# A mixer's output projection in two halves: squares ahead of the next stage's weight roundings, one low part behind the first half's evictions

## What was changed

On ScalarE, `mout0`'s evictions start at once: squares 0 and 1, then the rounding of the last `mout1` unit, then squares 2 and 3; the dummy Sqrt that loads the function table comes before the wait for the last `ACC` instead of after it. On VectorE the low part of that last `mout1` unit moves from before `mout0`'s evictions to behind them. In `mout1` ScalarE squares a chunk before it rounds the `up2` unit that belongs to the same turn, not after. VectorE's low parts of `up2` units 2 and 3, which were made at chunks 3 and 5 of the residual update, are now made in `mout1`'s walk (unit 2, after chunk 2's eviction) and at chunk 4 of the update (unit 3). TensorE's program is the same.

```diff
-            def act(self, eng, it, u):
+            def act(self, eng, it, u, mid=None):
                 st, T = self.st, self.st.T
                 for g in range(self.G):
                     if st.unit_of[g] == u:
+                        if mid and g == 2:
+                            mid()
                         group_done(eng, st, it, g)
...
                 hi(22)
-                hi(23)
...
                 lo(22)
-                lo(23)
                 eng.wait_ge(*A.past("og15"))
...
         c_mout1 = NormedSteps(mout1, "g3", 1.0, 4)
+        c_mout1.order = {"act": [(0, c_mout1.act), "split"], "dve": [(0, c_mout1.dve), "split"], "pool": ["split"]
+                         + [(0, c_mout1.pool)]}
...
             if kind == "dve":
                 c_mout0.before(eng)
                 c_mout0.dve(eng, 0, 3)
+                split_lo(eng, mout1, 0, 3)
                 c_mout0.dv.wait(eng, 0, "acc3")
             if kind == "act":
-                c_mout0.act(eng, 0, 3)
+                c_mout0.act(eng, 0, 3, lambda: split_hi(eng, mout1, 0, 3))
+                warm(eng, ACT.Sqrt)
                 c_mout0.dv.wait(eng, 0, "acc3")
-                warm(eng, ACT.Sqrt)
-            normed(mout1, c_mout1, a3, n4, {3: [2], 5: [3]})
+            normed(mout1, c_mout1, a3, n4, {4: [3]})
```

## The program it belongs to

```python
def rmsnorm(x, g):
    y = x * lax.rsqrt(jnp.mean(x * x, axis=-1, keepdims=True) + EPS)
    return y * g

y = from_blocks(hs) * jax.nn.sigmoid(og)            # the mLSTM mixer's heads
y = y @ a_w_out                                     # 1024 x 1024: mout0 and mout1
h = h + rmsnorm(y, gn[3])
h = h + 0.5 * rmsnorm(swiglu(rmsnorm(h, gn[4]), ffn_w_in[1], ffn_w_out[1]), gn[5])   # up2, down2
```

## Baseline

| what | value |
|---|---|
| time, median of 3 runs | 1259.97 us (1258.79 to 1260.63) |
| profiled execution's own time | 1258.97 us |
| span of the profiled execution | 1257.2 us |
| TensorE busy | 1239.2 us, 99% of the span |
| VectorE busy | 888.0 us, 71% |
| ScalarE busy | 762.9 us, 61% |
| GpSimd busy | 279.2 us, 22% |
| share of the chain that ended last | PE 92%, DVE 4%, ACT 2%, issue 1% |
| TensorE busy from 336.5 to 341.4 us | 3.30 of 4.90 us |
| TensorE busy from 341.4 to 353.0 us | 11.03 of 11.60 us |
| granted TensorE clock in both stretches | 1.00 |

### Its profile

How to read it: one execution, slowest core, us unless ns; L and a number is a source line. 1 busy time by engine, 2 the same in 40 slices (tenths; PEclk the granted TensorE clock), 3 DMA queues, 4 the chain that set the end, 5 groups by cost and what they waited for, 6 DMA issues and landing times.

```text
span 1257.2 us, 28670 instructions
## 1 busy us (share of the span) xinstructions
PE 1239.2 (99%) x10528; PEld 1213.8 (97%) x10528; DVE 888.0 (71%) x1627; ACT 762.9 (61%) x1284; POOL 279.2 (22%) x240
## 2 busy tenths in 40 slices
PE   9999999999999999999999999999999999999997
PEld 9999999998999999999999989999999989999997
DVE  6766556887787765587796557777766797877654
ACT  6544444598564445468876676666665576766642
POOL 0000000010000000028875320344530131444400
PEclk9999999999999999999999999999999999999999
DMA  7655465464356656646647134865577525665473
GB/s 248 203 170 176 138 173 180 146 193 133 103 175 203 186 155 186 209 131 217 187 155 207 56 102 144 226 196 185 162 204 205 168 69 168 185 190 184 134 205 104
DMA packets 89164, 212.53 MB, mean 169 GB/s; under 512 B 19509, under 2 KB 35701, under 8 KB 88960
## 3 DMA queue, kind: packets, MB, share of 16 engines
q1 hardware_dynamic: 86608, 204.32, 52.6%
q0 software_dynamic: 1632, 6.46, 2.1%
q10 hardware_dynamic: 848, 0.72, 0.2%
HBM read 208.41 MB, written 3.06 MB: 168 GB/s over the span
## 4 chain that ended last, share of the span: by engine, by line
PE 92%; DVE 4%; ACT 2%; issue 1%; DVEq 0%; ACTq 0%
PE bank L624 21%; PE bank L626 21%; PE bank L625 21%; PE bank L3077 3%; PE bank L3078 3%; PE bank L3079 3%; PE bank L1725 1%; PE bank L3212 1%; PE bank L1727 1%; PE bank L1726 1%; DVE wl L479 1%; PE bank L3730 1%; PE bank L3732 1%; PE bank L3731 1%; PE bank L583 1%
## 5 line engine op out<-in xcount | busy, mean ns | idle before, releaser
L474 ACT ACTIVATE wh<-raw 128x1024 fp32r<-128x1024 f32 (+2 forms) x418 | 402.0, 969 | 333.3 <-PE bank L626 288.8
L479 DVE TENSOR_TENSOR wl<-raw,wh 128x1024 fp32r<-128x1024 f32 (+3 forms) x348 | 380.4, 1097 | 139.8 <-ACT wh L474 139.0
L624 PE MATMUL bank<-XH,wh 128*128 128x256 f32 (+1 forms) x1432 | 406.5, 284 | 1.3 <-DVE XL L1064 1.2
L626 PE MATMUL bank<-XH,wl 128*128 128x256 f32 (+1 forms) x1432 | 405.9, 283 | 0.0
L625 PE MATMUL bank<-XL,wh 128*128 128x256 f32 (+1 forms) x1432 | 405.6, 283 | 0.0
L624 PEld LDWEIGHTS bank<-XH,wh 128*128 128x128 f32 x1432 | 270.6, 189 | 2.2 <-DVE XL L1064 1.4
L626 PEld LDWEIGHTS bank<-XH,wl 128*128 128x128 f32 x1432 | 271.0, 189 | 0.0
L625 PEld LDWEIGHTS bank<-XL,wh 128*128 128x128 f32 x1432 | 269.5, 188 | 0.0
L479 POOL TENSOR_TENSOR wl<-raw,wh 128x1024 fp32r<-128x1024 f32 x70 | 168.9, 2421 | 268.0 <-ACT wh L474 267.8
L624 PE MATMUL bank<-AH,wh 128*128 128x256 f32 (+1 forms) x704 | 198.9, 283 | 0.0
L626 PE MATMUL bank<-AH,wl 128*128 128x256 f32 (+1 forms) x704 | 198.7, 282 | 0.0
(11 more groups left out here) (401 smaller groups left out, 2274.6 us busy)
## 6 DMA issues: line engine op xcount, KB each, us to landing
raw<-in_w_up SPq DMA_DIRECT2D x170, 512.0 KB, 4.4
raw<-in_w_down SPq DMA_DIRECT2D x64, 384.0 KB, 3.4
raw<-in_w_down SPq DMA_DIRECT2D x64, 320.0 KB, 3.2
raw<-in_w_gvz SPq DMA_DIRECT2D x32, 512.0 KB, 4.5
raw<-in_w_gout SPq DMA_DIRECT2D x16, 512.0 KB, 4.6
raw<-in_w_gqk SPq DMA_DIRECT2D x12, 512.0 KB, 4.0
raw<-in_w_mv SPq DMA_DIRECT2D x8, 512.0 KB, 4.6
raw<-in_w_mqk SPq DMA_DIRECT2D x8, 512.0 KB, 5.0
```

The costliest lines, as they stand in the source:

```text
L474: eng.activation(WH[s][:, 0:n, :], raw[s][:, 0:n, :], ACT.Copy).then_inc(s_hi[s], 1)
L479: eng.tensor_tensor(WL[s][:, 0:n, :], raw[s][:, 0:n, :], WH[s][:, 0:n, :].bitcast(F32), ALU.subtract).then_inc(s_lo[s], 1)
L624: eng.matmul(out, WH[s][:, i, :], xh, start=start, stop=False)
L626: mm = eng.matmul(out, WL[s][:, i, :], xh, start=False, stop=stop)
```

## On the chip

New time over old: 0.9985, so close to no change.

| | before | after |
|---|---|---|
| time, median of 19 runs each | 1259.36 us | 1257.27 us |
| ratio, with its 95% interval | | 0.9985 (0.9979 to 0.9992) |
| profiled execution's own time | 1258.97 us | 1256.92 us |
| span of the profiled execution | 1257.2 us | 1255.1 us |
| TensorE busy from 336.5 to 341.4 us | 3.30 us | 4.19 us |

The kernel became faster by 0.15% (0.08 to 0.21%), about 1.9 us by the ratio. The forecast was 1258.5 us, between 1257.3 and 1260.2; beside the 1259.97 us it started from, that was 1.5 us off. The median of 1257.27 us lies on the lower bound of that range; 0.9985 of 1259.97 us would be 1258.1 us, well inside it. One of the 19 runs of the kernel before took 4259.7 us, and the ratio is of fast runs alone.

What follows compares the result with a forecast made beforehand. TensorE was taken as the bound (99% busy). Removing two of its waits, 1.0 + 0.5 = 1.5 us off (0.12%), nearly all reaching the end, gave 1258.5 us, range 1257.3 to 1260.2.

Steps and rivals of the forecast that it cites:

- the first wait: TensorE's 1.0 us wait before the mean of the squares, because ACC for chunk 6 is late; predicted to go.
- First step: Before the mean of the squares: evictions starting at 325.4 save roughly 1.5 us, so TensorE's wait of 1.0 us goes.
- Second step: TensorE's 0.7 us wait for the first XH: a latency chain (reciprocal, spread, first chunk) that the change leaves alone.
- Third step: Inside up2's opening: moving one low part into mout1's walk makes later chunks 1.1 us earlier; the 0.5 us XL wait goes.
- Fourth step: End of the kernel: nearly all of the 1.5 us off reaches it, as TensorE is full afterwards.
- The risk that was named: Last mout1 unit's low part, or that before chunk 7's eviction, slips; TensorE stands 2 us or more, time 1263.0 us.

## Review

### Why the prediction was right, and where its sum was off

The forecast was 1.5 us off 1259.97, a gain of 0.12%; measured was a ratio of 0.9985 (0.9979 to 0.9992), about 1.9 us, and 1257.27 us. Direction and places held; one term was less than half of what it is, and of why the first wait was there the prediction had only a part.

**The main cause.** TensorE is the bound (99% busy) and its program did not change; the kernel became faster because two stretches in which TensorE waited for VectorE between the mixer's output projection and the next stage became shorter, by 1.14 and 1.13 us in the trace. The first runs from the start of the projection's last square to the next stage's first matmul; the second from there through that stage's opening, in which TensorE takes the eight input chunks as they come, to the first matmul of the weight unit behind it. They are independent: with the new orders of ScalarE and VectorE but the next stage's low parts left where they were in the residual update, the first stretch fell from 4.78 to 3.64 us and the second stayed (12.69 against 12.67), ratio 0.9988 (0.9979 to 0.9997); with the move of those low parts alone the first stayed (4.79) and the second fell from 12.67 to 11.54, ratio 0.9990 (0.9981 to 0.9999). The split rests on these distances in one trace of each kernel; the times alone don't tell the parts from the whole, as their intervals overlap.

**First step: the wait of 1.0 us before the mean goes, as the evictions start earlier.** That it goes is right; the reason given is only a part. The sum of squares of chunk 6 was added at 337.36 us, 0.67 after TensorE's work was over (the last square's start, 336.69); now that addition starts 1.76 us ahead of this point, 2.43 us earlier, and is done 1.34 us ahead of it. The prediction put two causes side by side, the late start of the first half's evictions behind a rounding and a low part, and the rounding ahead of each square in the second half. The runs rank them: with the first half's part alone (its squares first, its low part behind the evictions, the Sqrt ahead of the wait) the stretch fell to 3.63 us, the whole gain; with the second half's order alone (square before rounding) it fell to 3.99, and the two together gave 3.64. So the squares placed ahead of the roundings are not needed for this gain. The three edits of the first half were not separated by any run.

But the low part that was moved still stands ahead of chunk 6's addition, now between the two halves, and VectorE starts on its work for the two halves hardly earlier (10.53 us ahead of the last square instead of 10.17). What went is idle time of VectorE. Before, it stood 1.56 us between the halves, waiting for ScalarE, whose square of chunk 4 came behind a rounding of 1.04 us:

```profile
331.82 1.04 ACT L474 ACTIVATE wh<-raw 128x1024 fp32r<-128x1024 f32 x1
332.76 0.36 ACT L1016 ACTIVATE sqb<-bank 128x256 f32<-128x256 f32 x1
```

```profile
333.23 0.48 DVE L1000 TENSOR_SCALAR YG<-bank,vec 128x256 f32<-128x256 f32 x1 [1.56 <-ACT sqb L1016]
```

After, the moved low part of 1.22 us runs at that place and nothing is left of the 1.56 us; with the first half's part alone 0.34 us is left, with the second half's order alone 0.61. Before, VectorE ran behind that row without a pause up to chunk 6's addition, so the delay there came out at the end. Measured against the last square, that addition started 1.66 us earlier with the first half's part alone, where the prediction had that part save roughly 1.5. By the Trainium skill (PSUM — Partial Sum Buffer, section "Engine vs sequencer instructions") the queues of ScalarE and VectorE are strict first in, first out; the trace agrees: before, ScalarE's square of chunk 6 was done at 335.57, and VectorE scaled that chunk only at 336.96, behind a low part of 1.22 us that had started at 335.83.

**Second step: the chain of reciprocal, spread and first chunk stays.** Right: TensorE's wait for the first high part of the input (XH) is 0.7 us in all six profiles.

**Third step: the wait for a low part of the input (XL) in the opening is worth 0.5 us.** That moving one of the weights' low parts out of the residual update takes it away was right; this term was mis-sized: it measured 1.13 us. The prediction took the one wait that TensorE's list of waits named. From one chunk's first matmul to the next's TensorE needs 1.42 us when nothing holds it. Before, chunk 2 (counted from 0) took 1.72, chunk 4 2.15 and the last one, up to the next unit, 1.68; after, 1.42, 1.43 and 1.45. That is 0.30 + 0.72 + 0.23, and 0.01 at chunk 0, less 0.13 at chunk 3 (1.36 before, 1.49 after). Only chunk 4 had a row among TensorE's matmul waits. Even its 0.46 us is short. TensorE's matmuls before, at that place:

```profile
348.30 0.28 PE L580 MATMUL bank<-XH,wl 128*128 128x256 f32 x1
349.04 0.74 PE L583 MATMUL bank<-XL,wh 128*128 128x256 f32 x4 [0.46 <-DVE XL L746]
349.62 0.28 PE L579 MATMUL bank<-XH,wh 128*128 128x256 f32 x1
```

From start to start this is 0.74 us, where two matmuls in a stream stand 0.12 apart: 0.62 were lost. The row counts from the end of a matmul shown as 0.28 long, so it leaves out 0.28 - 0.12 = 0.16 us. The four matmuls behind the stall then took 0.58 us to the next chunk's first, 0.11 more than the 0.47 of an undisturbed chunk. The other two stalls leave so small a gap between the shown matmuls (0.03 us at chunk 2, 0.13 at the last) that no row names them. By the Trainium skill (Perfetto Trace Analysis, section "Identifying the Most-Contended Engine") the busy share of matmuls is not a good measure of how close a kernel is to its limit, because pipelined instructions look smaller in the trace. Here the busy share misleads too, but the other way, and the measurement decides: a matmul is shown longer (0.28 us) than the distance to the next one's start (0.12), and the overlap makes the idle time in the rows too small, 1.0 in the list for 1.14 in the first stretch and 0.5 for 1.13 in the opening.

The size can be read from what ends the opening. VectorE's low part of the unit behind it, before:

```profile
352.86 1.23 DVE L479 TENSOR_TENSOR wl<-raw,wh 128x1024 fp32r<-128x1024 f32 x1 [0.77 <-ACT wh L474]
```

It is done at 354.09, and TensorE begins that unit at 354.14; after, done at 352.30 (351.07 + 1.23), begun at 352.35; the 0.05 us between them is the same in all six profiles. Measured from the opening's first matmul, this low part started at 11.39 us before and at 10.26 after, 1.13 earlier, which is the whole gain of the opening. So what counted was how much shorter the chain of the residual update became by one operation of 1.22 us, and not one wait inside it. The prediction had this figure: it expected every chunk behind the moved operation some 1.1 us earlier. For the XL of chunks 2 and 4 that holds (1.14 us each); that of chunk 3 came at the same place (4.72 and 4.71 us), since the low part that is left now stands ahead of it.

**Fourth step: nearly all of it reaches the end.** Right as far as it can be seen: the two stretches gave 2.27 us, the spans differ by 2.1, the timed runs by about 1.9 with an interval from 1.0 to 2.6 us (1 less the ratio's bounds, times 1259.36). The part of the span behind the opening is 902.75 to 903.06 us long in all six profiles, so nothing was given back there beyond these 0.3 us, which the profiles can't resolve.

**The risk that was named: a delayed low part slips and TensorE stands 2 us or more.** It didn't. The low part of the last `mout1` unit ended at 331.37, 3.0 us before TensorE was done with the unit ahead of it (334.35); the prediction had almost 3 us. How far it could slip before TensorE stands wasn't tried.

### What to carry to other kernels

Where TensorE is full, look for its few stalls at the joins between stages, and follow each back along the fixed order of the engine that releases it: the gain came from putting an operation of VectorE's into the 1.56 us that it would otherwise have waited for ScalarE, and from moving one operation of 1.22 us, needed only later, out of a chain that TensorE follows chunk by chunk into a gap that VectorE had anyway. Size such stalls by the distance between the starts of two landmarks in TensorE's timeline, less the same distance in an undisturbed stretch, and not by the sum of the wait rows. Independent stalls on one serial path add up (1.14 + 1.13 = 2.27 here), but two remedies for the same stall don't (the first half's part 1.15 and the second half's order 0.79 us alone, 1.14 together).

### What the runs showed that was not expected

The position of one and the same point of the program, the projection's last square some 337 us into the span, differs by up to 0.83 us between the six profiled kernels (336.37 to 337.20), though TensorE, which sets it, shows no wait from 305 us up to it in any of them; in the pair of before and after a difference of this kind (0.48, and 0.51 at 26 us) was there ahead of everything that was changed. The 0.83 us is over a third of the whole effect, so two spans alone would not have settled it; distances between marks agree within 0.02 us where nothing that sets them differs (first stretches of 3.63, 3.64 and 3.64; openings of 12.67 to 12.69).
